# A hybrid encoder layer on eight cores: tiles turned into columns by DMA transposes in place of TensorE transposes with a ScalarE copy

## The chip, the cores and the metric

The kernel runs on the 8 cores of one Trainium2 chip (two dies of four cores). The metric is the device time of the slowest core in microseconds, as the median of several executions. The cores don't talk to each other: each works on half of one of four sequences, 4096 tokens that it owns and 1024 more that its attention windows reach, so 5120 tokens in all.

## What is computed

One layer of a bidirectional encoder: half-step SwiGLU, a mixer of two attention groups, half-step SwiGLU again, a final norm.

```python
D_MODEL, BATCH, SEQ, D_FF = 1024, 4, 8192, 2816

def reference(x, positions, ...):
    cos, sin = rope_tables(positions)
    x = x + 0.5 * swiglu(rms_norm(x, norm_ffn1), w_gate1, w_up1, w_down1)
    x = x + mixer(rms_norm(x, norm_mix), w_in, a_sink, w_out, cos, sin)
    x = x + 0.5 * swiglu(rms_norm(x, norm_ffn2), w_gate2, w_up2, w_down2)
    return rms_norm(x, norm_final)

def mixer(h, w_in, a_sink, w_out, cos, sin):
    proj = h @ w_in                   # 1024 -> 2304: q, k, v of group A and of group B
    ...                               # rotary on q and k
    a_out = banded_attention(aq, ak, av, 128, sink=a_sink)
    # group B: windows (128, 1), (512, 4), (2048, 16), merged by their softmax denominators
    cat = concatenate([a_out, b_out])
    return cat @ w_out
```

## The kernel before

The program has five passes, one after the other, with tensors in HBM between them.

1. `ffn_pass("ffn1")`: 10 tiles of 512 tokens. The weights stay in SBUF in bf16 (loaded and cast on GpSimd's DMA queue). A tile is four blocks of 128 tokens. For each block, `norm_sub(i, s, 0)` loads x (SP's queue), takes the mean square on ScalarE (Square with an accumulated sum, then a square root), the reciprocal on VectorE, and multiplies by it and by the gain on VectorE, which gives the bf16 block `h`. `norm_sub(i, s, 1)` turns it: eight 128x128 transposes on TensorE into PSUM bank 7 and one copy of 128x1024 on ScalarE from there into `hT`, where a tile of 512 tokens stands with its channels on the partitions. `gate_up(i, f)` does 16 matmuls for one of 22 blocks of the hidden dimension, Silu on ScalarE and the product on VectorE; `down_sub(i, s)` does 44 matmuls for 128 tokens, loads x again for the residual add and stores.
2. `phase1b`, the projection: 40 tiles of 128 tokens. `stage_a` loads and normalises, `stage_t` turns (eight transposes, one ScalarE copy), `stage_mm` multiplies by W_in, `stage_c` does the rotary work on VectorE and GpSimd, the casts on ScalarE, and the store.
3. `phase2`, attention. It has transposes of its own on TensorE, which stay.
4. `phase2c`, the merge: 32 tiles of 128 tokens. `stage_a` loads the output of group A (`oas`), the three outputs of group B (`obs`, 780 KB) and x, adds the three and divides, so that `cat` holds both groups side by side; `stage_t` turns `cat`; `stage_mm` multiplies by W_out; `stage_r` adds to x and stores. The weights of the second FFN are loaded ahead of W_out in the same queue.
5. `ffn_pass("ffn2")`: 8 tiles, with the final norm in `down_sub`.

No scheduler orders the work. Each engine runs its instructions in the order in which `pg.op` is called, and waits on semaphores where a tile that it reads or writes was last used by another engine. A DMA that SP issues is such an instruction as well: it waits in SP's order. The order of the calls is written out by hand. In the FFN the blocks of the next tile are normalised and turned in between the gate/up groups of this one; in the projection and the merge the next tile's stages stand around this tile's matmuls:

```python
            for i in range(n_tiles):                       # ffn_pass
                for f in range(NFC):
                    gate_up(i, f)
                    if i + 1 < n_tiles:
                        if f in (1, 6, 11, 16):
                            norm_sub(i + 1, (f - 1) // 5, 0)
                        if f in (5, 10, 15, 20):
                            norm_sub(i + 1, (f - 5) // 5, 1)
...
                if k + 1 < n_sub:                          # phase2c
                    stage_a(k + 1)
                stage_mm(k)
                if k + 1 < n_sub:
                    stage_t(k + 1)
                stage_r(k)
```

The buffers for x, `h`, `cat` and the turned tiles are double (slot k % 2), so a load of tile k + 2 waits until tile k has been used; the load of x in the merge waits until the sum of tile k has been stored from the same buffer.

Of the kernel before, what the change touches and what calls it, by code (L numbers as in the profile page):

```python
# [13 lines left out]
P = 128  # L14
DM = 1024
DFF = 2816
NFC = 22
NDC = 8
# [152 lines left out]
def build_program(cfg):  # L171
# [28 lines left out]
    pg = Prog()  # L200
    _FENCE.clear()
    stack = contextlib.ExitStack()
    with stack:
# [10 lines left out]
        def A16(off, dims, p0=0, n=P):  # L214
            assert off % 2 == 0
            return bass.AP(big16, p0 * ROW16 + off // 2, [[ROW16, n]] + [list(d) for d in dims])
# [7 lines left out]
        def PS16(bank, dims, off=0, p0=0, n=P):  # L224
            return bass.AP(ps16, p0 * 8192 + bank * 1024 + off, [[8192, n]] + [list(d) for d in dims])
# [5 lines left out]
        bankT = [Tile("bank%d" % i) for i in range(8)]  # L231
# [4 lines left out]
        t_const = Tile("const")  # L236
        ident = A16(o_ident, [[1, P]])
# [50 lines left out]
        def ffn_pass(name, n_tiles, wdr, gain_k, src_d, dst_d, final_gain_k=None, src_dep=None, pre=None):  # L288
# [7 lines left out]
            o_h = [sb.alloc(DM * 2) for _ in range(2)]  # L296
# [8 lines left out]
            t_xn = [Tile() for _ in range(2)]; l_xn = [pg.lane() for _ in range(2)]  # L305
            t_xr = [Tile() for _ in range(2)]; l_xr = [pg.lane() for _ in range(2)]
            l_st = [pg.lane() for _ in range(2)]
            t_h = [Tile() for _ in range(2)]
            t_hT = [[Tile() for _ in range(4)] for _ in range(2)]
            t_act = [Tile() for _ in range(NFC)]  # L310
# [5 lines left out]
            def norm_sub(i, s, part):  # L316
                k = i * 4 + s
                sl = k % 2
                hb = i % 2
                if part == 0:  # L320
                    src = DR(src_d, (i * TT + s * P) * DM, [[DM, P], [1, DM]])
                    xa = A32(o_xn[sl], [[1, DM]])
                    pg.op("sp", lambda e: e.dma_start(out=xa, in_=src), writes=[t_xn[sl]], lane=l_xn[sl],
                          extra_deps=([src_dep[k]] if src_dep else ()))
                    col = small_col()
                    ha = A16(o_h[sl], [[1, DM]])
                    ss = rms_stats(xa, t_xn[sl], t_stat, col, ha, t_h[sl])
                    pg.op("dve", lambda e: e.scalar_tensor_tensor(out=ha, in0=xa, scalar=ss, in1=gain_a,
                                                                  op0=ALU.mult, op1=ALU.mult),
                          reads=[t_xn[sl], t_stat, t_gain], writes=[t_h[sl]])  # L330
                else:
                    def tr(e):
                        ins = None
                        for dc in range(NDC):
                            ins = e.transpose(out=PS16(bT, [[1, P]], off=dc * P),
                                              in_=A16(o_h[sl] + dc * P * 2, [[1, P]]), identity=ident)
                        return ins
                    pg.op("pe", tr, reads=[t_h[sl], t_const], writes=[bankT[bT]])
                    dst = A16(o_hT[hb] + s * P * 2, [[TT, NDC], [1, P]])
                    pg.op("act", lambda e: e.copy(out=dst, in_=PS16(bT, [[P, NDC], [1, P]])),  # L340
                          reads=[bankT[bT]], writes=[t_hT[hb][s]])

            def gate_up(i, f):
                hb = i % 2
# [77 lines left out]
        def phase1b(n_sub, x1_stores):  # L422
# [4 lines left out]
            for hf in range(2):  # L427
                src = DR(win_d, hf * 1152, [[INW, P], [P * INW, NDC], [1, 1152]])
                dst = A16(o_win + hf * 1152 * 2, [[INW, NDC], [1, 1152]])
# [12 lines left out]
                  reads=[t_rope], writes=[t_rope])  # L442
# [33 lines left out]
            o_hb = [sb.alloc(DM * 2) for _ in range(2)]  # L476
            o_hT2 = [sb.alloc(NDC * P * 2) for _ in range(2)]
# [11 lines left out]
            bT = 7  # L489
# [3 lines left out]
            def stage_a(k):  # L493
# [8 lines left out]
                                                              op0=ALU.mult, op1=ALU.mult),  # L502
                      reads=[t_xa[sl], t_stat, t_gain], writes=[t_hb[sl]])

            def stage_t(k):
                sl = k % 2

                def tr(e):
                    ins = None
                    for dc in range(NDC):  # L510
                        ins = e.transpose(out=PS16(bT, [[1, P]], off=dc * P),
                                          in_=A16(o_hb[sl] + dc * P * 2, [[1, P]]), identity=ident)
                    return ins
                pg.op("pe", tr, reads=[t_hb[sl], t_const], writes=[bankT[bT]])
                pg.op("act", lambda e: e.copy(out=A16(o_hT2[sl], [[1, NDC * P]]), in_=PS16(bT, [[1, NDC * P]])),  # L515
                      reads=[bankT[bT]], writes=[t_hT2[sl]])

            def stage_mm(k, gis):
                sl = k % 2
# [393 lines left out]
        def phase2c(att_stores, n_sub):  # L913
# [19 lines left out]
            def stage_a(k):  # L933
# [19 lines left out]
                                                       in1=A32(o_rd, [[1, 8], [0, 64]]), op=ALU.mult),  # L953
                      reads=[t_ob3[sl], t_rd], writes=[t_cat[sl]])

            def stage_t(k):
                sl = k % 2

                def tr(e):
                    ins = None  # L960
                    for dc in range(NDC):
                        ins = e.transpose(out=PS16(bT, [[1, P]], off=dc * P),  # L962
                                          in_=A16(o_cat[sl] + dc * P * 2, [[1, P]]), identity=ident)
                    return ins
                pg.op("pe", tr, reads=[t_cat[sl], t_const], writes=[bankT[bT]])
                pg.op("act", lambda e: e.copy(out=A16(o_cT[sl], [[1, NDC * P]]), in_=PS16(bT, [[1, NDC * P]])),  # L966
                      reads=[bankT[bT]], writes=[t_cT[sl]])

            def stage_mm(k):
                sl = k % 2  # L970
# [121 lines left out]
```

How the kernel before makes its waits and increments, by code:

```python
            def body(e):  # L132
                seen = {}
                for o in prog.ops[eng_name]:
                    for d in o.deps:
                        if seen.get(d.dom, 0) >= d.val:
                            continue
                        e.wait_ge(sems[d.dom], d.val)
                        seen[d.dom] = d.val
                    ins = o.fn(e)
                    if o.inc:
                        ins.then_inc(sems[o.dom], 16 if o.is_dma else 1)
```

The softmax here doesn't subtract the row's maximum and nothing guards it: scores larger than these inputs give would overflow.

## Time and profile before

| | |
|---|---|
| median of 3 timed runs | 4010.03 us (4002.93 to 4044.45) |
| profiled execution, slowest core (die 1 at a lower clock) | 4227.3 us |
| profiled execution, core 0 (read here) | 4006.9 us, mean granted clock 0.880 |
| busy share of core 0's span | TensorE 77%, VectorE 34%, ScalarE 30%, GpSimd 11% |
| moved by DMA | 351.01 MB, 88 GB/s over the span |

How to read it: the busy shares are a mean over five passes with different limits, so the passes are read one by one. Times are from the start of core 0's span. The first FFN runs to about 1224 us, the projection from 1283 to 1718, attention to 2607, a wait for W_out to 2731, the merge to 3023, the second FFN from 3059 to the end.

### The profile page before, as it was taken

How to read it: one execution, taken by the hardware profiler on the slowest of the kernel's cores; microseconds unless marked ns; L12 is line 12 of the kernel's file. 1: busy time of each engine (PE TensorE's matmuls, PEld its weight loads, DVE VectorE, ACT ScalarE, POOL GpSimd, SP SyncE). 2: the span in 40 equal slices, each digit the busy share in tenths (PEclk: the TensorE clock that was granted, in tenths of full speed). 3: DMA queues.
4: the chain of work that ended last, by engine and by line, in shares of the span. 5: the costliest groups of instructions: out<-in, count | busy, mean ns of one | idle time of the engine just before them, and what ended most of it. 6: DMA issues, size and time to landing. Idle time of an engine off the chain costs nothing.

```text
span 4227.3 us, 52232 instructions; the slowest of 8 cores (3993.4 to 4227.3 us)
## 1 busy us (share of the span) xinstructions
PE 3356.9 (79%) x17618; PEld 1633.4 (39%) x17618; DVE 1364.2 (32%) x2924; ACT 1207.3 (29%) x2001; POOL 434.5 (10%) x574
## 2 busy tenths in 40 slices
PE   6899999999999779884555555540664999999998
PEld 2344444444444334432434434430221444444443
DVE  2112111211121155553435656650343222222222
ACT  3113212321230022221444545540111333333321
POOL 0000000000000034447100110120000000000000
PEclk9888888888888778896556767775877999999999
DMA  9410111011101243332123343359665011111110
GB/s 175 91 50 26 60 45 50 25 60 45 45 31 40 59 107 105 104 110 73 36 67 105 113 137 110 110 128 157 210 208 181 31 55 60 60 60 60 54 47 30
DMA packets 144357, 351.01 MB, mean 83 GB/s; under 512 B 11680, under 2 KB 55008, under 8 KB 144096
## 3 DMA queue, kind: packets, MB, share of 16 engines
q1 hardware_dynamic: 88064, 196.76, 14.8%
q0 software_dynamic: 56032, 150.91, 13.3%
q8 instruction: 147, 2.41, 0.2%
q14 instruction: 114, 0.93, 0.1%
HBM read 279.90 MB, written 109.31 MB: 92 GB/s over the span
## 4 chain that ended last, share of the span: by engine, by line
PE 62%; DMA 10%; DVE 8%; issue 7%; ACT 5%; POOL 4%; another core or an unknown queue 3%; DVEq 0%; SPq 0%; ACTq 0%; POOLq 0%
PE ps L352 36%; PE ps L382 18%; DMA big<-qkvs 4%; ACT big L783 3%; PE ps L776 3%; DMA big<-obs 2%; POOL big L554 2%; DMA x1s<-big 2%; DVE big L732 1%; ACT big L272 1%; PE ps L813 1%; DVE big L799 1%; PE ps L708 1%; DVE big L542 1%
## 5 line engine op out<-in xcount | busy, mean ns | idle before, releaser
L352 PE MATMUL ps<-big 128*128 128x512 bf16 x6336 | 1534.6, 409 | 10.9 <-DMA big<-w_up 9.4
L352 PEld LDWEIGHTS ps<-big 128*128 128x128 bf16 x6336 | 653.0, 104 | 858.7 <-issue 496.1
L382 PE MATMUL ps<-big 128*128 128x512 bf16 x3168 | 764.9, 409 | 29.8 <-DVE big L363 16.2
L363 DVE TENSOR_TENSOR big<-big,ps 128x512 bf16<-128x512 f32 x396 | 272.5, 688 | 1123.9 <-PE ps L352 1004.6
L361 ACT ACTIVATE big<-ps 128x512 f32<-128x512 f32 x396 | 236.5, 597 | 1244.3 <-PE ps L352 1243.4
L382 PEld LDWEIGHTS ps<-big 128*128 128x128 bf16 x3168 | 326.8, 104 | 467.8 <-issue 289.4
L783 ACT ACTIVATE big<-ps 128x512 bf16<-128x512 f32 (+2 forms) x596 | 355.5, 627 | 266.5 <-PE ps L776 161.9
L526 PE MATMUL ps<-big 128*128 128x512 bf16 (+1 forms) x1600 | 367.7, 395 | 3.4 <-ACT big L515 1.5
L776 PE MATMUL ps<-big 128*128 128x256 bf16 x1232 | 296.0, 340 | 81.9 <-ACT big L783 77.8
L799 DVE TENSOR_TENSOR big<-big 128x512 bf16<-128x512 bf16 (+1 forms) x596 | 230.7, 404 | 345.8 <-ACT big L783 294.1
L389 DVE SCALAR_TENSOR_TENSOR big<-ps,big 128x512 f32<-128x512 f32 x144 | 99.6, 691 | 609.1 <-PE ps L382 607.2
L977 PE MATMUL ps<-big 128*128 128x512 bf16 x512 | 152.8, 466 | 160.6 <-DMA big<-w_out 121.9
L813 PE MATMUL ps<-big 128*128 128x65 bf16 x2464 | 202.7, 217 | 58.7 <-DVE big L851 49.6
L272 ACT ACTIVATE big<-big 128x1024 bf16<-128x1024 f32 x144 | 152.1, 1056 | 305.4 <-DVE big L389 283.6
L708 PE MATMUL ps<-big 128*128 128x128 bf16 x558 | 79.0, 280 | 201.2 <-DMA big<-qkvs 176.3
L526 PEld LDWEIGHTS ps<-big 128*128 128x128 bf16 x1600 | 166.8, 106 | 185.2 <-issue 126.4
L813 PEld LDWEIGHTS ps<-big 128*128 128x128 bf16 x2464 | 179.3, 115 | 114.7 <-issue 76.4
L554 POOL TENSOR_TENSOR big<-big 128x512 bf16<-128x512 f32 (+1 forms) x160 | 157.3, 994 | 220.1 <-DVE big L549 214.5
L399 POOL DMA_DIRECT2D x1s<-big x40 | 21.4, 534 | 1416.0 <-DVE big L389 1416.0
L776 PEld LDWEIGHTS ps<-big 128*128 128x128 bf16 x1232 | 110.9, 115 | 112.8 <-issue 105.2
L977 PEld LDWEIGHTS ps<-big 128*128 128x128 bf16 x512 | 56.8, 115 | 247.3 <-issue 215.8
L966 ACT COPY big<-ps 128x1024 bf16<-128x1024 bf16 x32 | 32.4, 1012 | 389.0 <-PE ps L962 370.8
(75 smaller groups left out, 1931.1 us busy)
## 6 DMA issues: line engine op xcount, KB each, us to landing
big<-x1s SPq DMA_DIRECT2D x136, 512.0 KB, 4.4
big<-x SPq DMA_DIRECT2D x80, 512.0 KB, 5.8
x1s<-big POOLq DMA_DIRECT2D x72, 512.0 KB, 2.9
big<-obs SPq DMA_DIRECT2D x32, 780.0 KB, 7.0
qkvs<-big POOLq DMA_DIRECT2D x40, 611.0 KB, 3.5
obs<-big POOLq DMA_DIRECT2D x75, 260.0 KB, 2.5
out<-big POOLq DMA_DIRECT2D x32, 512.0 KB, 2.9
big<-qkvs SPq DMA_DIRECT2D x5, 2322.0 KB, 11.0
```

The lines of the kernel that those rows point to most:

```text
L272: pg.op("act", lambda e: e.activation(out=junk_ap, in_=x_ap, func=AF.Square, scale=1.0 / 32.0, accum_out=ss), reads=[t_x], writes=[t_stat, ...
L352: ins = e.matmul(out=PS32(bank, [[1, TT]]), lhsT=A16(o_w + (dc * DFF + f * P) * 2, [[1, P]]), rhs=A16(o_hT[hb] + dc * TT * 2, [[1, TT]]), ...
L361: pg.op("act", lambda e: e.activation(out=sg, in_=PS32(bg, [[1, TT]]), func=AF.Silu), reads=[bankT[bg]], writes=[t_sg[f % 2]])
L363: pg.op("dve", lambda e: e.tensor_tensor(out=A16(o_act + f * TT * 2, [[1, TT]]), in0=sg, in1=PS32(bu, [[1, TT]]), op=ALU.mult), reads=[t_s ...
L382: ins = e.matmul(out=PS32(bank, [[1, 512]]), lhsT=A16(o_act + (f * TT + s * P) * 2, [[1, P]]), rhs=A16(o_wd + (f * DM + hf * 512) * 2, [[1 ...
L526: ins = e.matmul(out=PS32(gi, [[1, cw]]), lhsT=A16(o_hT2[sl] + dc * P * 2, [[1, P]]), rhs=A16(o_win + (dc * INW + c0) * 2, [[1, cw]]), sta ...
L554: pg.op("pool", lambda e: e.tensor_tensor(out=A16(o_row[sl] + dst_c * 2, [[64, H], [1, 64]]), in0=tA, in1=A32(o_tB[j], [[64, H], [1, 64]]) ...
L776: ins = e.matmul(out=PS32(sb0, [[1, 2 * P]], off=i * 2 * P), lhsT=A16(o_kT[buf] + (kc * NKB * P + (jb - j0) * P) * 2, [[1, P]]), rhs=A16(o ...
L783: pg.op("act", lambda e: e.activation(out=A16(o_pT[pi], [[1, nb * 2 * P]]), in_=PS32(sb0, [[1, nb * 2 * P]]), func=AF.Exp, scale=0.125), r ...
L799: pg.op(meng, lambda e: e.tensor_tensor(out=pa, in0=pa, in1=ma, op=ALU.mult), reads=[t_pT[pi], t_const], writes=[t_pT[pi]])
L813: ins = e.matmul(out=PS32(bo, [[1, 65]], off=(h % 4) * 65), lhsT=A16(o_pT[pi] + (i * 2 + hi) * P * 2, [[1, P]]), rhs=A16(o_kv[buf] + ((jb ...
L977: ins = e.matmul(out=PS32(bank, [[1, 512]]), lhsT=A16(o_cT[sl] + cc * P * 2, [[1, P]]), rhs=A16(o_wo + (cc * DM + hf * 512) * 2, [[1, 512] ...
```

## The change

In the three places that turn a bf16 tile of 128 tokens x 1024 channels, the eight transposes on TensorE and the copy on ScalarE are replaced by one DMA transpose that SP issues, from SBUF to SBUF. It reads the same tile and writes the same layout. Its place in the program is the same, but it now stands in SP's order, among the loads. Each place has two DMA semaphores, one for each slot.

```diff
@@ ffn_pass, norm_sub part 1
-                    def tr(e):
-                        ins = None
-                        for dc in range(NDC):
-                            ins = e.transpose(out=PS16(bT, [[1, P]], off=dc * P),
-                                              in_=A16(o_h[sl] + dc * P * 2, [[1, P]]), identity=ident)
-                        return ins
-                    pg.op("pe", tr, reads=[t_h[sl], t_const], writes=[bankT[bT]])
                     dst = A16(o_hT[hb] + s * P * 2, [[TT, NDC], [1, P]])
-                    pg.op("act", lambda e: e.copy(out=dst, in_=PS16(bT, [[P, NDC], [1, P]])),
-                          reads=[bankT[bT]], writes=[t_hT[hb][s]])
+                    pg.op("sp", lambda e: e.dma_start_transpose(out=dst, in_=A16(o_h[sl], [[1, DM]])),
+                          reads=[t_h[sl]], writes=[t_hT[hb][s]], lane=l_tr[sl])
@@ phase1b, stage_t (the eight transposes and the copy go in the same way)
+                pg.op("sp", lambda e: e.dma_start_transpose(out=A16(o_hT2[sl], [[P, NDC], [1, P]]),
+                                                            in_=A16(o_hb[sl], [[1, DM]])),
+                      reads=[t_hb[sl]], writes=[t_hT2[sl]], lane=l_tr[sl])
@@ phase2c, stage_t (likewise)
+                pg.op("sp", lambda e: e.dma_start_transpose(out=A16(o_cT[sl], [[P, NDC], [1, P]]),
+                                                            in_=A16(o_cat[sl], [[1, DM]])),
+                      reads=[t_cat[sl]], writes=[t_cT[sl]], lane=l_tr[sl])
```

What it does to the order of the engines, at three places. SP's queue at the end of the merge and the start of the second FFN, before (L935, L938 and L941 are the loads of `oas`, `obs` and x of the last tile, L323 the load of a block for the norm, L373 the loads for the residual add):

```order
L935 DMA big<-oas 128x512
L938 DMA big<-obs 128x3x520
L941 DMA big<-x1s 128x1024
L246 DMA big<-gains 128x1024 x2
L323 DMA big<-x1s 128x1024 x8
L373 DMA big<-x1s 128x1024 x4
```

The same place after the change, from the last tile but one of the merge:

```order
L924 DMA big<-oas 128x512
L927 DMA big<-obs 128x3x520
L930 DMA big<-x1s 128x1024
L949 DMA_TRANSPOSE big<-big 128x8x128
L924 DMA big<-oas 128x512
L927 DMA big<-obs 128x3x520
L930 DMA big<-x1s 128x1024
L949 DMA_TRANSPOSE big<-big 128x8x128
L246 DMA big<-gains 128x1024 x2
L324 DMA big<-x1s 128x1024
L334 DMA_TRANSPOSE big<-big 128x8x128
L324 DMA big<-x1s 128x1024
```

Between the loads of one tile and those of the next there now stands a transpose, and eight loads in a row have become one load, one transpose, and so on.

SP's queue from the end of the first FFN into the projection, before:

```order
L373 DMA big<-x 128x1024 x8
L246 DMA big<-gains 128x1024
L437 DMA big<-pos 128x40
L438 DMA big<-invf 128x32
L497 DMA big<-x1s 128x1024 x40
```

And after:

```order
L367 DMA big<-x 128x1024 x8
L246 DMA big<-gains 128x1024
L431 DMA big<-pos 128x40
L432 DMA big<-invf 128x32
L491 DMA big<-x1s 128x1024
L503 DMA_TRANSPOSE big<-big 128x8x128
L491 DMA big<-x1s 128x1024
L503 DMA_TRANSPOSE big<-big 128x8x128
```

The forty loads of the projection stood alone; now a transpose of the tile before stands ahead of each but the first.

TensorE's order from the last tiles of the first FFN into the projection, before (L335 and L511 are the transposes, L352 gate and up, L382 down, L526 the projection):

```order
L335 MATMUL ps<-big 128x128 x8
L352 MATMUL ps<-big 128x512 x16
L382 MATMUL ps<-big 128x512 x176
L352 MATMUL ps<-big 128x512 x352
L382 MATMUL ps<-big 128x512 x176
L511 MATMUL ps<-big 128x128 x8
L526 MATMUL ps<-big 128x512 x24
L511 MATMUL ps<-big 128x128 x8
L526 MATMUL ps<-big 128x512 x8
L526 MATMUL ps<-big 128x256 x8
```

And after:

```order
L346 MATMUL ps<-big 128x512 x352
L376 MATMUL ps<-big 128x512 x176
L346 MATMUL ps<-big 128x512 x352
L376 MATMUL ps<-big 128x512 x176
L515 MATMUL ps<-big 128x512 x32
L515 MATMUL ps<-big 128x256 x8
```

The transposes are gone from between the matmuls, and the five groups of a projection tile follow each other without one in between.

## Rows read from the trace of the kernel before

**Rows 1.** Spans of the cores: time from first to last instruction, mean granted clock.

```profile
core 0: 4006.9 us, clock 0.880
```

**Rows 2.** Windows by stage, core 0: start and end, length, busy times, granted clock, DMA share.

```profile
41.00:1224.00 1183.00, 1151.73 (x5437) 530.99 (x5548) 257.47 (x370) 306.00 (x437) 20.83 (x39) 0.99 0.22 63
...
1283.00:1718.00 435.00, 355.25 (x1875) 175.46 (x1912) 241.94 (x678) 123.89 (x274) 212.66 (x279) 0.96 0.29 102
...
2731.00:3023.00 292.00, 175.09 (x744) 73.87 (x758) 110.26 (x184) 31.37 (x31) 16.55 (x31) 0.81 0.63 202
...
3059.00:4007.00 948.00, 923.88 (x4359) 425.91 (x4448) 251.74 (x360) 303.79 (x457) 17.03 (x32) 0.99 0.14 51
```

**Rows 3.** Timeline of the projection: start, length, engine, line, operation, count, idle before.

```profile
1412.73 0.41 DVE L542 TENSOR_TENSOR big<-ps,big 128x256 f32<-128x256 f32 x1
...
1413.02 3.61 PE L526 MATMUL ps<-big 128*128 128x512 bf16 x15
...
1415.58 1.07 ACT L272 ACTIVATE big<-big 128x1024 bf16<-128x1024 f32 x1
...
1417.40 1.28 DVE L501 SCALAR_TENSOR_TENSOR big<-big 128x1024 bf16<-128x1024 f32 x1
```

**Rows 4.** Timeline of the merge, and its obs loads in the chain.

```profile
2893.89 0.32 SPq L935 DMA_DIRECT2D big<-oas  x1
2894.30 0.39 SPq L938 DMA_DIRECT2D big<-obs  x1
...
2902.07 0.70 DVE L945 TENSOR_TENSOR big<-big 128x520 f32<-128x520 f32 x1 [7.13 <-DMA big<-obs]
...
2904.05 0.69 DVE L951 TENSOR_TENSOR big<-big 128x512 bf16<-128x512 f32 x1 [0.17 <-DVE big L949]
2904.66 1.48 DVE L989 TENSOR_TENSOR big<-ps,big 128x512 f32<-128x512 f32 x2
...
2912.13 0.32 SPq L941 DMA_DIRECT2D big<-x1s  x1
...
2741.39 7.05 DMA big<-obs
...
3005.54 6.72 DMA big<-obs
```

**Rows 5.** Timeline of TensorE in the first FFN, around eight transposes.

```profile
1017.40 0.61 PE L335 MATMUL ps<-big 128*128 128x128 bf16 x8
1017.84 17.43 PE L352 MATMUL ps<-big 128*128 128x512 bf16 x78
```

**Rows 6.** DMA issues, core 0: count, size, median time to landing.

```profile
big<-x1s SPq DMA_DIRECT2D x136, 512.0 KB, 3.6
big<-x SPq DMA_DIRECT2D x80, 512.0 KB, 5.1
...
big<-obs SPq DMA_DIRECT2D x32, 780.0 KB, 7.2
...
big<-qkvs SPq DMA_DIRECT2D x16, 516.0 KB, 4.0
...
big<-qkvs SPq DMA_DIRECT2D x16, 256.0 KB, 2.8
...
big<-qkvs SPq DMA_DIRECT2D x21, 64.0 KB, 2.4
```

**Rows 7.** Timeline of the first FFN's head, TensorE, and its wait for w_down.

```profile
13.54 1.01 PE L335 MATMUL ps<-big 128*128 128x128 bf16 x8 [13.54 <-DVE big L328]
...
41.36 19.02 PE L352 MATMUL ps<-big 128*128 128x512 bf16 x78 [7.79 <-DMA big<-w_up]
...
PE ps L382 <- DMA big<-w_down: 13.6, 1, 13.6
```

**Rows 8.** Timeline of the second FFN's head, TensorE: first transposes, first matmuls.

```profile
3041.05 1.01 PE L335 MATMUL ps<-big 128*128 128x128 bf16 x8 [18.72 <-DVE big L328]
...
3059.43 3.15 PE L352 MATMUL ps<-big 128*128 128x512 bf16 x7 [1.46 <-ACT big L340]
```

More of the change, by code:

```diff
@@ L307, in ffn_pass @@
             l_st = [pg.lane() for _ in range(2)]
+            l_tr = [pg.lane() for _ in range(2)]
             t_h = [Tile() for _ in range(2)]
@@ L503, in stage_a @@
                       reads=[t_xa[sl], t_stat, t_gain], writes=[t_hb[sl]])
+            l_tr = [pg.lane(), pg.lane()]
             def stage_t(k):
                 sl = k % 2
[L508 to L516, printed above, removed]
+                pg.op("sp", lambda e: e.dma_start_transpose(out=A16(o_hT2[sl], [[P, NDC], [1, P]]),
+                                                            in_=A16(o_hb[sl], [[1, DM]])),
+                      reads=[t_hb[sl]], writes=[t_hT2[sl]], lane=l_tr[sl])
             def stage_mm(k, gis):
@@ L954, in stage_a @@
                       reads=[t_ob3[sl], t_rd], writes=[t_cat[sl]])
+            l_tr = [pg.lane(), pg.lane()]
             def stage_t(k):
                 sl = k % 2
[L959 to L967, printed above, removed]
+                pg.op("sp", lambda e: e.dma_start_transpose(out=A16(o_cT[sl], [[P, NDC], [1, P]]),
+                                                            in_=A16(o_cat[sl], [[1, DM]])),
+                      reads=[t_cat[sl]], writes=[t_cT[sl]], lane=l_tr[sl])
             def stage_mm(k):
```

## The prediction

> **What bounds the kernel now.** First the spans and clocks of the cores. The profiled execution left die 1 at a lower clock, so I read core 0, of the undisturbed die: 4006.9 us [rows 1], 3.1 us under the median of 4010.03 of the three timed runs. The sum below is made against 4006.9 and the 3.1 us are added at its end. A difference under 1% (40 us) is not told from no change here.
>
> Then the table of windows by stage [rows 2]. In both FFN passes TensorE is busy for 97% of the time (1151.73 of 1183 us, 923.88 of 948 us) at a granted clock of 0.99, so nearly all of it at the 2.4 GHz level. There the end is set by TensorE's stream, and every instruction taken out of it counts. The projection pass (1283 to 1718 us) takes 10.9 us for each of its 40 tiles, the merge pass (2731 to 3023 us) about 9.4 us for each of 32. In neither is TensorE the bound: 355 of 435 us and 175 of 292 us.
>
> The timeline of one projection tile shows its loop [rows 3]: Square of tile k+2 on ScalarE starts at 1415.58, the normalisation on VectorE ends at 1417.40 + 1.28 = 1418.68, then VectorE's and GpSimd's rotary work and ScalarE's casts follow, and only after those casts comes the next Square, 10.9 us later. TensorE's transposes, which wait for the normalisation, hang on the side of that loop.
>
> The timeline and the chain of the merge pass show a loop through SP's queue and the DMAs [rows 4]: oas load at 2893.89, obs load at 2894.30, VectorE's sums from 2902.07 (7.1 us idle until the obs data landed) to 2904.05 + 0.69 = 2904.74, residual adds from 2904.66, store, and SP issues the x load that waits for such a store at 2912.13. In the chain the obs loads of every second tile follow each other; fifteen stand there from 2741.39 to 3005.54, so 28 tiles take 264.15 us, 9.43 us each.
>
> **What goes.** Eight transposes sit between two matmul groups: they start at 1017.40 and the next matmul starts at 1017.84 [rows 5], so 0.44 us of TensorE's stream, with no wait ahead of them. Of the 72 calls in the two FFN passes 64 stand inside the loop (9 tiles x 4 and 7 x 4; the first four of each pass stand ahead of it). 64 x 0.44 = **28.2 us less**. The copies from bank 7 on ScalarE go too; ScalarE is busy for 306 of 1183 us and for 31 of 292 us [rows 2] and bounds neither FFN nor merge, so they count nothing. In the projection the copy lies in ScalarE's idle time before the casts: nothing either.
>
> **What comes: two unknown prices.** Each of the 144 calls becomes one DMA transpose of 256 KB from SBUF to SBUF. The trace has none, so I need I, the time for which SP is held by issuing one, and L, from issue to landing.
> I: SP takes 0.39 us for the obs load with its three blocks per partition [rows 4]. If SP has to push the eight 128-column blocks apart, 8 x 0.39 = 3.1 us. I take 2.0, nearer to the eight blocks, since that is what the instruction names.
> L: a 256 KB load lands in 2.8 us, 64 KB in 2.4 us [rows 6]. The low end is 3.0; eight blocks landing one after another would be 8 x 2.4 = 19.2 us. I take I + 2.8 and some wait among other traffic, 5.5 us: like the one DMA, since pieces of one DMA overlap.
>
> **What moves.** The heavier part is SP's order. SP runs its queue in order, and the transpose now stands in it and waits for the normalised tile. Every load behind it starts no earlier. Before, the loads ran up to two tiles ahead.
>
> FFN, inside the loop: the norm of the next 128 rows comes five gate/up groups later (80 matmuls, 17.4 us [rows 5]), and the transposed tile is needed a whole down phase later. A load of 3.6 us [rows 6] plus I and the norm fit in this: **0**. If I passed about 6 us, that cover would end.
> First FFN's head: behind the first transposes (13.54 [rows 7]) three more blocks of 128 rows now take I + 0.2 + load 5.1 [rows 6] + norm 3.1 (1415.58 to 1418.68 [rows 3]) = 10.4 us each in series, with L 36.7 us, to 50.2. The first matmul stood at 41.36, held by w_up, so 8.9 us more; but TensorE waits for w_down later on, 13.6 us [rows 7], and this covers it. **0**.
> Second FFN's head: the first transposes ran at 3041.05 and the first matmul at 3059.43 [rows 8]. After the change each further 128 rows cost I + 0.1 + load 3.6 + 0.1 + norm 3.1 = 8.9 us in series; 3041.05 + 3 x 8.9 + L 5.5 + 0.1 = 3073.4, **13.9 us more**.
> Projection, loop: the load for tile k+2 is now issued behind the transpose of tile k+1. The norm's end is 1418.68 - 10.9 = 1407.8; I + 0.2 + 3.6 later, at 1413.6, the data is there, before Square at 1415.58: hidden while I is under 4.0. The transposed tile must be there early enough for VectorE's rotary step on the fourth bank, at 1412.73 + 10.9 = 1423.6: 32 matmuls at 3.61 / 16 = 0.22 us [rows 3] take 7.1 us, so TensorE must start by 1416.4; L may be 8.4 us. **0** for I = 2.0 and L = 5.5. At its start, once, the second tile's load is no longer ahead: 2.0 + 0.2 + 3.6 + 3.1 - 1.3 = **7.6 us more**.
> Merge, loop: the obs load of tile k+1 stands behind the transpose of tile k, which waits for tile k's sums. One tile is then: oas issue to obs issue 0.41, obs landing O, VectorE's wake-up 0.1, its four steps 2.67 (2902.07 to 2904.74), SP's wake-up 0.1, I: 3.28 + O + I. O was 7.2 us [rows 6], each time with a 512 KB x load just ahead of it in the same queue; now that load comes behind, since it waits for a store. 516 KB land in 4.0 us. Between these I take 6.0, above the middle, as the store of 512 KB and the transpose still run beside it. 3.28 + 6.0 + 2.0 = 11.28 against 9.43: 31 x 1.85 = **57 us more**. L does not bind here: matmuls, adds (7.47 us from 2904.66 to the load that waits for the store at 2912.13) and store fit behind it until L is near 11.
>
> **Sum:** -28.2 + 13.9 + 7.6 + 57 = +50, 4006.9 + 50 + 3.1 = **4060 us**.
>
> **Two rules of the Trainium skill on L.** "VectorE: DVE Perf Modes", The three transpose paths, gives 390 ns for a 128x128 bf16 transpose on TensorE and 1309 ns through the DMA crossbar, and advises TensorE where PSUM may be the target. The trace shows 0.44 us for eight on TensorE, 55 ns each in the stream, so the first figure does not hold in this stream; the second, taken eight times, would be an estimate of 10.5 us for L. "Advanced Engine Details and Errata", X-Bar Transpose (TRN2), says on the contrary that transpose DMAs are as fast as regular ones, which would be the 2.8 us row. The first is the mechanism of rival 2, the second that of rival 1.
>
> **Rivals.**
> 1. *The issue is as cheap as a plain DMA's* (I 0.39, L 3.0, O still 6.0). For it: SP's rows, none above 0.39. Merge 9.67 per tile, +7; head 3041.05 + 3 x 7.3 + 3.1, +6.6; projection start +6; FFN -28.2. 4002 us, no change. It holds up to I near 1.2.
> 2. *The blocks go through one after another.* With L = 10.5 the projection loses (10.5 - 8.4) / 2 per tile, as the way from transpose over matmuls, rotary work and casts back to the next Square spans two tiles: 40 x 1.05 = 42. Merge +57 to +80 (the latter if its matmuls run at the lower clock level), head +19, start +8, FFN -28: 4115 us. With L = 19.2 and I = 3.1: projection +216, merge (19.2 + 3.7 + 7.5 + 0.5) / 2 = 15.4 per tile, +187, head +31, start +9, FFN -28: 4425 us. It decides from L = 8.4 on. For it: the instruction names eight blocks. Against: plain DMAs of many runs show no such series.
> 3. *The merge pass gets faster*, since its obs load no longer stands behind an x load: O 4.7, I 0.39, 8.4 us per tile, -33; with -28.2 + 6.6 + 6: 3961 us, faster. Against: the DMA share is 0.63 there [rows 2], and the store still runs beside the load. It needs I + O under 5.6.
> 4. *The change does not do what it says in the FFN*: the matmul groups wait for the DMA's semaphores as long as the transposes took. Then 28 us do not go: 4088 us.
>
> **How the numbers follow.** Forecast 0.42, its own range 4020 (I 1.2, O 5.6) to 4115 (I 3.1, O 6.5); rival 1 0.27; rival 2 0.20; rival 3 0.06; rival 4 0.05. The range 3985 to 4210 leaves out rival 3 and the upper half of rival 2, some 17 in 100. Faster by over 1% (under 3970) is rival 3: 0.06. Within 1%: rival 1 and the cheap third of the forecast, 0.38. Slower: the rest, 0.56.
>
> **What the profile after would show.** FFN tiles 1.8 us shorter with no new idle time on TensorE (right), or idle time before L346 put down to a transpose (rival 4). SP's rows of the transposes: how long each holds the queue, and the time to landing in the list of DMA issues. In the merge pass, obs loads 11.3 us apart, each directly behind a transpose that waited for VectorE; under 9.5 is rival 1 or 3. In the projection 10.9 us per tile still; more means that I is above 4.0 or L above 8.4. The forecast is wrong first of all if SP is held much longer or shorter than 2 us: every microsecond of I is worth 31 + 3 us, and from 4.0 on 40 us more.

## The result, and the profile after

The changed kernel takes 4106.45 us (median of 4 runs, 4092.69 to 4106.83) against 4008.9 us for the kernel before in the same comparison: a ratio of 1.0231 [1.0194, 1.0267], slower by 93 us (78 to 107) on 4008.9. The traces show one execution each: core 0 of the kernel before, 4006.9 us [rows 1], and of the changed kernel its slowest core, 6, 4091.2 us (the eight lie between 4071.0 and 4091.2). The runs that were timed without a profile are some 14 us longer than this one, so the ledger below accounts for 84 us and not for 93. In some executions of any kernel here one die or both run at a lower granted clock; times, ratios and intervals leave these out, and "one execution" below means that a single other one was left.

I cut each span at events of TensorE: the first matmul with W_down, the end of the first FFN, the first and last matmul of the projection, the first and last of the merge, the first of the second FFN, the end. Columns in us; "head" in the last column but two is the time from the last merge matmul to the second FFN's first.

| | first W_down matmul | rest of FFN 1 | to projection | projection | attention, W_out wait | merge | second head | FFN 2 | span |
|---|---|---|---|---|---|---|---|---|---|
| before, core 0 | 138.0 | 1090.8 | 54.4 | 433.0 | 1014.9 | 291.3 | 37.1 | 947.5 | 4006.9 |
| after, core 6 | 184.5 | 1073.7 | 55.3 | 433.7 | 1012.8 | 347.8 | 48.7 | 934.6 | 4091.2 |
| difference | +46.5 | -17.1 | +0.9 | +0.7 | -2.1 | +56.5 | +11.6 | -12.9 | +84.3 |

The gain of the FFN loops is there (-30.0). Against it stand 114.6 us in the merge and in the two heads, and 46.5 of these are in the head that I had put at nothing.

The windows by stage of the changed kernel, columns as in [rows 2]. In the FFN passes TensorE is busy for 99 and 98% of the time at the 2.4 GHz level (1.00 and 0.99), and ScalarE has lost its copies. In the merge TensorE's busy time hardly grew; the stage grew around it.

```profile
96.00:1238.00 1142.00, 1125.79 (x5188) 507.85 (x5189) 255.30 (x367) 269.67 (x401) 19.77 (x37) 1.00 0.25 65
1312.00:1748.00 436.00, 348.37 (x1600) 160.03 (x1600) 240.67 (x675) 84.53 (x234) 210.61 (x277) 0.92 0.42 127
2762.00:3108.00 346.00, 182.92 (x508) 63.84 (x506) 109.67 (x183) 0.00 (x0) 16.55 (x31) 0.71 0.64 194
3157.00:4091.00 934.00, 915.23 (x4224) 413.08 (x4222) 251.67 (x360) 275.38 (x428) 17.04 (x32) 0.99 0.19 60
```

The two prices that the trace of before did not have are the time for which SP is held by issuing one transpose (I in the prediction) and the time from issue to landing (L). The rows are from the three source lines of the transposes (ns for which SP was held, minimum, median, maximum; then us to landing):

```profile
L334 SPq DMA_TRANSPOSE big<-big x72: 1237/1238/1627, 13.0 to 3912.0; - x72
...
DMA to landing us min/median/max: 3.0/3.1/19.4
...
L503 SPq DMA_TRANSPOSE big<-big x40: 1237/1238/1744, 1310.0 to 1736.0; - x40
...
DMA to landing us min/median/max: 3.0/3.1/3.5
...
L949 SPq DMA_TRANSPOSE big<-big x32: 1237/1238/1581, 2638.2 to 3098.2; - x32
...
DMA to landing us min/median/max: 3.0/3.1/16.0
```

So I is 1.24 us where I took 2.0, and L is 3.1 us where I took 5.5, except for single ones, at most 19.4. That maximum lies in the first FFN's head. SP's queue there, then TensorE's rows (columns as in [rows 3]):

```profile
13.01 1.50 SPq L334 DMA_TRANSPOSE big<-big  x1
14.57 0.56 SPq L324 DMA_DIRECT2D big<-x  x1
36.49 1.63 SPq L334 DMA_TRANSPOSE big<-big  x1
38.23 0.52 SPq L324 DMA_DIRECT2D big<-x  x1
57.94 1.32 SPq L334 DMA_TRANSPOSE big<-big  x1
59.35 0.52 SPq L324 DMA_DIRECT2D big<-x  x1
79.64 1.34 SPq L334 DMA_TRANSPOSE big<-big  x1
...
96.03 33.18 PE L346 MATMUL ps<-big 128*128 128x512 bf16 x144 [96.03 <-DMA big<-big]
135.75 47.60 PE L346 MATMUL ps<-big 128*128 128x512 bf16 x208 [6.54 <-ACT big L355]
184.51 5.77 PE L376 MATMUL ps<-big 128*128 128x512 bf16 x26 [1.16 <-DVE big L357]
```

and the long pieces of the chain of waits in that stretch (start, length, what):

```profile
14.57 18.61 DMA big<-x
...
38.23 16.27 DMA big<-x
...
59.35 16.85 DMA big<-x
...
79.64 16.04 DMA big<-big
...
109.98 20.86 DMA big<-x
```

One block takes 21 to 23.5 us from transpose to transpose, of which 16 to 19 are the load. By 18.8 us GpSimd has queued all ten weight loads, and from then on the DMA engines are over 90% busy. Each of these loads lands 2.4 to 3.6 us after the transpose ahead of it (that of 13.01 lands after 17.7 us, at 30.7; the load at 14.57 + 18.61 = 33.2). The first matmul stands at 96.03 instead of 41.36 [rows 7]. The last row of the chain costs once more: ScalarE has the next tile's Square ahead of a Silu, waits there for x, and TensorE waits 6.54 us for that Silu. The wait for w_down, 13.6 us before [rows 7], is gone: 54.7 + 6.5 - 13.6 = 47.6, against 46.5 in the table.

One tile of the merge, to be held beside [rows 4]:

```profile
2883.47 0.69 DVE L940 TENSOR_TENSOR big<-big 128x512 bf16<-128x512 f32 x1 [0.24 <-DVE big L938]
...
2884.29 1.24 SPq L949 DMA_TRANSPOSE big<-big  x1
2885.62 0.53 SPq L924 DMA_DIRECT2D big<-oas  x1
...
2886.24 0.40 SPq L927 DMA_DIRECT2D big<-obs  x1
...
2892.61 0.70 DVE L934 TENSOR_TENSOR big<-big 128x520 f32<-128x520 f32 x1 [7.05 <-DMA big<-obs]
...
2895.49 1.24 SPq L949 DMA_TRANSPOSE big<-big  x1
```

The loop is the one that was forecast: sums end, transpose, oas, obs, VectorE idle for 7.05 us, sums. One tile takes 11.2 us here. The second head has the same pattern, transposes 8.4 to 8.8 us apart:

```profile
3127.13 1.24 SPq L334 DMA_TRANSPOSE big<-big  x1
3128.42 0.58 SPq L324 DMA_DIRECT2D big<-x1s  x1
3135.68 1.24 SPq L334 DMA_TRANSPOSE big<-big  x1
...
3152.88 1.24 SPq L334 DMA_TRANSPOSE big<-big  x1
...
3156.57 4.00 PE L346 MATMUL ps<-big 128*128 128x512 bf16 x9 [48.69 <-DMA big<-big]
```

### The profile page after: what moved, and what is told of

Same layout as the page of the kernel before. It is cut to its first block, busy times and chain, and to the rows that moved or that the text cites. A ratio compares the mean times of both kernels' runs of the same rounds, so it can differ in the third digit from the quotient of the medians.

```text
span 4091.2 us, 50396 instructions; the slowest of 8 cores (4071.0 to 4091.2 us)
## 1 busy us (share of the span) xinstructions
PE 3067.8 (75%) x16466; PEld 1508.6 (37%) x16466; DVE 1364.3 (33%) x2924; ACT 1062.4 (26%) x1857; POOL 434.1 (11%) x574
## 2 busy tenths in 40 slices
DMA packets 296415, 388.65 MB, mean 95 GB/s; under 512 B 163744, under 2 KB 207072, under 8 KB 296160
## 4 chain that ended last, share of the span: by engine, by line
PE 57%; DMA 13%; DVE 9%; issue 6%; ACT 6%; POOL 3%; another core or an unknown queue 3%; SPq 2%; DVEq 0%; ACTq 0%; POOLq 0%
PE ps L346 33%; PE ps L376 17%; DMA big<-qkvs 5%; DMA big<-obs 4%; ACT big L772 3%; PE ps L765 3%; POOL big L543 2%; DMA big<-x 2%; PE ps L515 1%; ACT big L272 1%; PE ps L802 1%; DVE big L721 1%; DMA big<-big 1%; PE ps L697 1%
## 5 line engine op out<-in xcount | busy, mean ns | idle before, releaser
L346 PE MATMUL ps<-big 128*128 128x512 bf16 x6336 | 1377.6, 380 | 151.3 <-DMA big<-big 144.7
L346 PEld LDWEIGHTS ps<-big 128*128 128x128 bf16 x6336 | 621.4, 98 | 904.4 <-issue 161.4
L376 PE MATMUL ps<-big 128*128 128x512 bf16 x3168 | 686.6, 379 | 17.4 <-DVE big L357 17.4
L376 PEld LDWEIGHTS ps<-big 128*128 128x128 bf16 x3168 | 308.7, 98 | 395.3 <-issue 25.8
L515 PE MATMUL ps<-big 128*128 128x512 bf16 (+1 forms) x1600 | 348.4, 380 | 140.6 <-DMA big<-big 128.7
L961 PE MATMUL ps<-big 128*128 128x512 bf16 x512 | 184.9, 541 | 298.9 <-DMA big<-big 163.0
L272 ACT ACTIVATE big<-big 128x1024 bf16<-128x1024 f32 x144 | 152.0, 1056 | 883.5 <-issue 499.1
L515 PEld LDWEIGHTS ps<-big 128*128 128x128 bf16 x1600 | 160.0, 102 | 329.2 <-issue 197.6
L802 PEld LDWEIGHTS ps<-big 128*128 128x128 bf16 x2464 | 180.1, 116 | 116.7 <-issue 77.9
L961 PEld LDWEIGHTS ps<-big 128*128 128x128 bf16 x512 | 64.6, 130 | 418.9 <-issue 405.7
L277 DVE RECIPROCAL big<-big 128x1 f32<-128x1 f32 x144 | 23.6, 164 | 392.5 <-ACT big L275 375.8
L765 PEld LDWEIGHTS ps<-big 128*128 128x128 bf16 x1232 | 111.2, 115 | 113.1 <-issue 104.7
```

What stands on the lines that cost most here:

```text
L272: pg.op("act", lambda e: e.activation(out=junk_ap, in_=x_ap, func=AF.Square, scale=1.0 / 32.0, accum_out=ss), reads=[t_x], writes=[t_stat, ...
L346: ins = e.matmul(out=PS32(bank, [[1, TT]]), lhsT=A16(o_w + (dc * DFF + f * P) * 2, [[1, P]]), rhs=A16(o_hT[hb] + dc * TT * 2, [[1, TT]]), ...
L376: ins = e.matmul(out=PS32(bank, [[1, 512]]), lhsT=A16(o_act + (f * TT + s * P) * 2, [[1, P]]), rhs=A16(o_wd + (f * DM + hf * 512) * 2, [[1 ...
L515: ins = e.matmul(out=PS32(gi, [[1, cw]]), lhsT=A16(o_hT2[sl] + dc * P * 2, [[1, P]]), rhs=A16(o_win + (dc * INW + c0) * 2, [[1, cw]]), sta ...
L765: ins = e.matmul(out=PS32(sb0, [[1, 2 * P]], off=i * 2 * P), lhsT=A16(o_kT[buf] + (kc * NKB * P + (jb - j0) * P) * 2, [[1, P]]), rhs=A16(o ...
L802: ins = e.matmul(out=PS32(bo, [[1, 65]], off=(h % 4) * 65), lhsT=A16(o_pT[pi] + (i * 2 + hi) * P * 2, [[1, P]]), rhs=A16(o_kv[buf] + ((jb ...
```

## The experiments

The theory, A where an expectation says so: the transposes gain in the FFN loops, cost nothing in the projection, and lose in the two heads and the merge because SP runs in order and holds the next loads behind a waiting transpose. Against it stand, in turn, that the transposes' own price is what counts, or the order alone, or their traffic. Stage lengths below are medians over the eight cores; those of before are 137.8, 289.7 and 37.2 us for the first W_down matmul, the merge and the second head, 1090.6 and 947.3 us for the FFN passes. Diffs are against the kernel before unless they say otherwise.

**Where the loss sits: one place at a time.** DMA transposes only in the FFN loops, only in the two heads, only in the merge, and all of them issued by ScalarE's queue instead of SP's.

```diff
 # e1_ffn_loop_only; e2_heads_only has "i == 0"; e3_merge_only changes stage_t of phase2c alone
+                elif i > 0:
+                    dst = A16(o_hT[hb] + s * P * 2, [[TT, NDC], [1, P]])
+                    pg.op("sp", lambda e: e.dma_start_transpose(out=dst, in_=A16(o_h[sl], [[1, DM]])),
+                          reads=[t_h[sl]], writes=[t_hT[hb][s]], lane=l_tr[sl])
                 else:                       # eight TensorE transposes and the copy, as before
 # e4_all_from_scalar, against the changed kernel, in all three places
-                    pg.op("sp", lambda e: e.dma_start_transpose(...
+                    pg.op("act", lambda e: e.dma_start_transpose(...
```

> DMA transposes only for the 64 FFN blocks inside the tile loops; the first tile of each FFN pass, the projection and the merge keep TensorE transposes. Theory A (the loss comes from SP's order: loads held behind a transpose that waits, in the two heads and in the merge): here nothing that bounds is held, so only the gain is left, 64 x 0.44 = 28 us less, about 3981 us (3970 to 3995). Theory B (the DMA transposes themselves cost time, by their traffic and their hold on SP): no gain or a loss also here, 4005 us or more.

> DMA transposes only for the first tile of each FFN pass (eight blocks in all), the rest on TensorE. Theory A: the first FFN's first down matmul comes about 46 us later than before (184 against 138 us from the start), the second FFN starts 12 us later after the merge, so about 4068 us (4050 to 4080). The prediction on record had the first head at 0 and the second at 14 us: 4023 us. Theory B: eight transposes of 3 us each cost no more than some 25 us, under 4035 us.

> DMA transposes only in the merge pass. Theory A: the merge takes 11.1 us for a tile in place of 9.4, 31 x 1.75 = 54 us more, so about 4064 us (4050 to 4080). If the loss of the changed kernel were all in the heads, 4010 to 4025 us.

> All 144 DMA transposes as in the changed kernel, but issued from ScalarE's queue in place of SP's, where the copy from PSUM stood. Theory A: SP's loads run ahead as in the kernel before, so the merge is back at about 9.4 us for a tile, the second head loses at most 6 us, the first head 10 to 25 us, since its transposes still share the DMA engines with the weights; with 28 us less in the FFN loops about 4000 us (3980 to 4020). Theory B: the same transposes cost the same, 4080 us or more.

| | ratio to before | first W_down matmul | FFN 1, FFN 2 | merge | second head |
|---|---|---|---|---|---|
| loops only | 0.9947 [0.9923, 0.9971] | 139.6 | 1073.7, 934.2 | 287.3 | 37.4 |
| heads only | 1.0124 [1.0084, 1.0165] | 178.0 | 1088.3, 946.9 | 288.3 | 47.2 |
| merge only | 1.0147 [1.0098, 1.0195] | 135.6 | 1090.2, 946.7 | 351.2 | 38.9 |
| all, from ScalarE | 1.0042 [1.0007, 1.0076] | 145.8 | 1073.7, 934.3 | 328.9 | 39.3 |

The stages add: each place alone shows in its own stage nearly what it shows in the full change (178.0 against 184.5 us for the first W_down matmul: the full change turns the second tile's blocks among the weight loads too, and the wait of 6.54 us for a Silu is not in the trace of the heads alone). With the projection alone (1.0000, below) the separate changes add up to +2.2%, against +2.3% for the full one. The first kernel is slightly faster than the kernel before (its interval lies below 1) and has the lowest ratio of this study. Its loops gain 16.9 + 13.1 = 30 us, its time only 21: in the profiled execution the first FFN took 1101 us on cores 4 and 5, against 1073.7 on the six others. Between 200 and 500 us of the profiled execution core 5 (first row) had no more waits than core 0 (second), but a granted clock of 0.94 instead of 1.00:

```profile
200.00:500.00 300.00, 298.12 (x1304) 131.21 (x1303) 67.52 (x97) 77.68 (x115) 4.26 (x8) 0.94 0.23 58
...
200.00:500.00 300.00, 295.75 (x1349) 134.33 (x1375) 70.09 (x101) 77.68 (x115) 4.81 (x9) 1.00 0.22 61
```

With the transposes out of SP's way the heads are nearly mended (145.8 and 39.3). In the first head the transposes themselves are no faster, but the loads of x, now in a queue without them, land in 8.3 to 11.2 us, where they took 16 to 19 us behind a transpose in the same queue. These are the four loads and four transposes that core 0 issued between 13 and 50 us:

```profile
L324 SPq DMA_DIRECT2D big<-x x4: 328/328/328, 13.2 to 47.6; - x4
...
DMA to landing us min/median/max: 8.3/9.4/11.2
...
L334 ACTq DMA_TRANSPOSE big<-big x4: 1513/3254/11631, 13.2 to 47.6; - x4
...
DMA to landing us min/median/max: 18.2/19.7/26.4
```

But the merge keeps 328.9 - 289.7 = 39 us, which is why the time missed the expectation. Its transposes now land in 7.1 us (core 0), beside loads that were issued ahead of them. They have come onto the chain of waits of that stage: on core 0 it is obs loads (29%), stores (18%), landing of transposes (18%) and matmuls (16%), where the full change (core 6) has obs loads (58%), SP's hold (11%) and VectorE's steps, and no landing of a transpose.

```profile
L949 ACTq DMA_TRANSPOSE big<-big x32: 1247/1249/4040, 2588.0 to 3022.7; - x32
...
DMA to landing us min/median/max: 5.0/7.1/21.2
```

**Does the projection hide it, and where does its cover end?** First the transposes of the projection alone; then, on top of the kernel before, four of them per tile, three into buffers that nobody reads, so that SP is held for 5.4 us: past the 4.0 us that the prediction gave as the end of the cover.

```diff
 # e5_projection_only: stage_t of phase1b as in the change; e10_projection_four adds behind it
+                for j in range(3):
+                    pg.op("sp", lambda e, j=j: e.dma_start_transpose(out=A16(o_scr[j], [[P, NDC], [1, P]]),
+                                                                     in_=A16(o_hb[sl], [[1, DM]])),
+                          reads=[t_hb[sl]], writes=[t_scr[j]], lane=l_scr[j])
```

> DMA transposes only in the projection pass. By the prediction on record the loop hides them (I under 4.0 us, L under 8.4 us; the profile of the changed kernel shows 1.24 and 3.1 us), and by that profile the pass took 433.7 us in place of 433.0: within 5 us of the kernel before. If the longer distance between transposed tile and matmul or the lost load distance cost something there, 10 us or more.

> DMA transposes in the projection alone, each issued four times (three into scratch tiles that nobody reads), so SP is held for 4 x 1.33 = 5.3 us per tile. The prediction on record put the end of the cover at 4.0 us: beyond it the x load comes late for the next Square, 1.3 to 1.5 us per tile, 40 tiles: the pass grows from 433 to some 490 us (465 to 550 if the copies also delay the load in the DMA engines). If the pass hides more than that, it stays at 433 us.

One transpose: ratio 1.0000 [0.9983, 1.0017], the pass 436.5 us against 432.6, within the 5 us that I had expected. Four: 1.0274 [1.022, 1.0328], the projection 544.0 us instead of 432.6. SP's rows on core 1, and the Square that now waits for the load:

```profile
1407.39 1.22 SPq L510 DMA_TRANSPOSE big<-big  x1
...
1408.71 3.95 SPq L514 DMA_TRANSPOSE big<-big  x3
...
1412.75 0.52 SPq L498 DMA_DIRECT2D big<-x1s  x1
...
1416.94 1.06 ACT L272 ACTIVATE big<-big 128x1024 bf16<-128x1024 f32 x1 [1.54 <-DMA big<-x1s]
```

So with SP held for 5.4 us (1407.39 to 1412.75) the loop goes through SP and the load behind it, 13.1 us from one tile's first transpose to the next (1407.39 to 1420.50). The cover ends somewhere between 1.24 and 5.4 us; that it ends at 4.0 was not measured. The size was under-expected (some 490 us): 111 us over 40 tiles is 2.8 each, twice the part of 5.4 that lies beyond 4.0.

**The merge: the order, or the transpose?** TensorE transposes as before, but the oas load waits for the sums of the tile before, so that SP's queue has the order of the changed kernel and no DMA transpose. Then the reverse: DMA transposes, with the oas and obs loads of tile k + 2 issued ahead of the transpose of tile k + 1. Then the second of these with the projection and the FFN loops changed as well.

```diff
 # e6_order_only (last_cat: VectorE's last operation on the tile before)
-                      writes=[t_cat[sl]], lane=l_cat[sl], extra_deps=att_stores)
+                      writes=[t_cat[sl]], lane=l_cat[sl], extra_deps=att_stores + last_cat)
 # e7_merge_loads_ahead, against stage_a of the changed merge (load_oo: its oas and obs loads); e8 adds the loops of e1 and the projection
+            load_oo(0); load_x(0); load_oo(1); load_x(1)
...
+                if k + 2 < n_sub:
+                    load_oo(k + 2)
                 if k + 1 < n_sub:
                     stage_t(k + 1)
                 stage_r(k)
+                if k + 2 < n_sub:
+                    load_x(k + 2)
```

> TensorE transposes everywhere as before; only SP's order in the merge is that of the changed kernel: the oas load of the next tile (and the obs and x loads behind it) waits until VectorE has finished cat of this tile. Theory A1 (the order alone makes the merge slower, whatever turns the tile): the merge stays at 11 us for a tile, about 4064 us. Theory A2 (the order costs little, since the obs load then lands about as soon; what costs is that SP is held for 1.24 us by each transpose and issues the next two loads more slowly behind it): 3.3 + 6.2 = 9.5 us for a tile, about 4012 us (4003 to 4025).

> DMA transposes in the merge only, but with the oas and obs loads of tile k+2 written ahead of the transpose of tile k+1 in SP's order, and the x load behind the adds of tile k. Theory A (loads held behind a waiting transpose): the merge comes back to 9.4 to 9.8 us for a tile, 4008 to 4025 us. If the transposes cost the merge by their traffic or their landing time, it stays at 10.5 us or more, 4045 us and up.

> The changed kernel with two places mended: the first tile of each FFN pass is turned on TensorE again, and in the merge the oas and obs loads stand ahead of the transpose. Theory A: the FFN gain of 28 us stays, the merge loses under 12 us: 3982 to 3995 us, close to the kernel with DMA transposes in the FFN loops alone. If either mend fails, 4010 us or more.

Order only: the merge 320.5 us, 10.3 us per tile, obs landing 7.1 us; one execution of 4039.44 us, so no interval. This is half of the loss, +31 of +57, and lies between the two expectations. Loads ahead: merge 316.3 us, 4041.83 us (one execution), and the 9.4 to 9.8 us per tile that I expected were missed. SP's hold no longer delays the loads, but the transpose lands behind them, like those from ScalarE:

```profile
L966 SPq DMA_TRANSPOSE big<-big x32: 1237/1540/5255, 2610.2 to 3044.0; - x32
...
DMA to landing us min/median/max: 5.0/7.3/22.2
```

The third kernel: 1.0016 [1.0003, 1.0029], first W_down matmul 141.1, merge 319.0; 3982 to 3995 us was expected and missed. The heads are mended, the merge isn't: its cost moves from the loads to the transpose. The chain of the merge with the loads ahead (core 0) is 38% landing of transposes, 27% matmuls, 18% stores and only 2.5% obs loads. In this edit the x load of tile k + 2, which waits for the store of tile k, stands ahead of the transpose of tile k + 2, so that landing, matmuls, adds and store follow each other and SP waits again. Whether another order of the x load would hide the transposes was not tried.

**The merge: what is one more transpose worth?** The changed merge with a second transpose of the same tile into a buffer that nobody reads, FFN and projection as before.

```diff
 # e9_merge_twice: behind the first transpose in stage_t of the changed merge
+                pg.op("sp", lambda e: e.dma_start_transpose(out=A16(o_scr, [[P, NDC], [1, P]]),
+                                                            in_=A16(o_cat[sl], [[1, DM]])),
+                      reads=[t_cat[sl]], writes=[t_scr], lane=l_scr)
```

> As the kernel with DMA transposes in the merge alone, with each transpose issued a second time into a scratch tile that nobody reads. If SP's hold on each transpose (1.24 us and a tenth) is on the path, the merge grows by another 31 x 1.35 = 42 us over the single transpose's 351 us, to about 393 us, some 4100 us in all. If only the order of the queue counted, it stays near 351 us and 4064 us.

The merge takes 392.6 us instead of 351.2, as expected (one execution of 4122.85 us): 41.4 / 31 = 1.34 us per tile, which is SP's hold of the second transpose and the step to the next row, 1.38 us in these (core 0):

```profile
2880.27 1.24 SPq L961 DMA_TRANSPOSE big<-big  x1
2881.59 1.28 SPq L964 DMA_TRANSPOSE big<-big  x1
2882.97 0.56 SPq L936 DMA_DIRECT2D big<-oas  x1
```

**The first head: order, or transposes?** The TensorE transposes as before, but the load of a block in the first tile waits until the block before it is normalised: SP's order without the DMA transposes.

```diff
 # e11_head_order_only (last_h: VectorE's normalisation of the block before)
-                          extra_deps=([src_dep[k]] if src_dep else ()))
+                          extra_deps=([src_dep[k]] if src_dep else last_h if i == 0 else ()))
```

> TensorE transposes everywhere as before; only in the head of the first FFN the x load of a block waits until the block before it has been normalised, as in the changed kernel. If the order makes the loss there (loads of 16 us each behind the weights, in series), the first down matmul moves from 138 to about 168 us (the last transposes' own landing of 16 us under the weights is not in it), some 4038 us in all. If it is the transposes' landing alone that makes it, under 145 us.

The first W_down matmul stays at 138.4 us (4008.63 us, one execution). My expectation of 168 was wrong. TensorE's rows of core 0:

```profile
13.08 1.01 PE L336 MATMUL ps<-big 128*128 128x128 bf16 x8 [13.08 <-DVE big L329]
27.16 1.01 PE L336 MATMUL ps<-big 128*128 128x128 bf16 x8 [13.07 <-DVE big L329]
...
50.82 1.01 PE L336 MATMUL ps<-big 128*128 128x128 bf16 x8 [10.52 <-DVE big L329]
53.29 7.08 PE L353 MATMUL ps<-big 128*128 128x512 bf16 x20 [1.46 <-ACT big L341]
```

A block every 11.5 to 14 us, the first matmul 12 us late (53.29), and the wait for w_down covers it, just as the prediction had it. The loads land in 8.6 us here (median of six), in the same weight traffic in which they took 16 to 21 behind a transpose. So the order alone costs nothing here; it is the transposes in the queue that make the loads late, as the run from ScalarE's queue shows from the other side.

**The FFN loops: is a second transpose hidden too?** The kernel with the loops alone, with each loop transpose done a second time into a buffer whose data nobody uses.

```diff
+                    pg.op("sp", lambda e: e.dma_start_transpose(out=A16(o_junk2, [[P, NDC], [1, P]]), in_=A16(o_h[sl], [[1, DM]])),
+                          reads=[t_h[sl]], writes=[t_junk2], lane=l_scr)
```

> As the kernel with DMA transposes in the FFN loops alone, with each issued a second time into a scratch tile that nobody reads. If the loops hide them, no change against it: FFN passes of 1073.7 us (behind the first tile) and 934.2 us, 3975 to 4000 us in all. If SP's hold is on the path there, 64 x 1.3 = 83 us more.

Ratio 0.9955 [0.9936, 0.9975], the FFN passes 1073.7 and 934.7 us as with one: hidden altogether in the loops. Only the first W_down matmul moves, from 139.6 to 156.7, because the second tile's blocks are turned while the weights still load. On core 0 SP was held for 12.52 us by one transpose, the load behind it landed at 122.1 us, and TensorE waited 21.38 us on that account (ScalarE has a Square ahead of the Silu again):

```profile
88.53 12.52 SPq L337 DMA_TRANSPOSE big<-big  x1
...
127.08 29.63 PE L360 MATMUL ps<-big 128*128 128x512 bf16 x128 [21.38 <-ACT big L369]
```

## Why the prediction was right or wrong

Slower was right, and 4106 us lies within the range. The forecast of 4060 us is 46 us short, and that this is so near to the 46.5 us of the first head is chance: in the ledger the sum of +50 falls 34 us short of +84 (46.5 more in the first head, 12 less in all other terms), and the other 12 us are between the profiled execution and the timed runs. One step is to blame.

**"First FFN's head ... 0" failed**: +46.5 us. The mechanism was named (blocks in series, cover by the wait for w_down), and the run with the order alone shows that mechanism and that cover. What failed are its sizes, 5.1 us for a load and 5.5 us for L: in this stretch the loads took 16 to 21 and the transposes 15 to 19 us. 41.4 + 8.9 became 96.0, and 13.6 us of cover don't reach that far. The 5.1 us is a median over a whole pass [rows 6]; in the first 60 us of the trace of before, beside the weight loads, it is 8.4 us:

```profile
big<-x SPq DMA_DIRECT2D x7, 512.0 KB, 8.4
```

That alone would not have mended the forecast: 13.54 + 3 x (1.24 + 0.2 + 8.4 + 3.1) + 3.1 is about 55, 14 us late, and the cover takes nearly all of it. What was missing is that a transpose is slow beside the weight loads, and that a load behind it in the same queue lands only after it. The second is shown: loads landed 2.4 to 3.6 us after the transpose ahead of them, in 8.6 us without transposes, and in 8.3 to 11.2 us with the transposes in ScalarE's queue. Why a transpose is five times as slow beside the weight loads was not taken apart.

- **Merge, +57, came as +56.5, by luck in the sizes: they offset each other.** The period of 11.28 came as 11.2: I is 1.33 with the step to oas and not 2.0; oas to obs is 0.62 and not 0.41; obs to sums 6.37 where O + 0.1 was 6.1; the four steps 2.75 and not 2.67, then 0.13 to the next transpose. That I is on the path is shown (1.34 us per extra transpose); that the order costs about half is shown by the run with the order alone (+31, one execution). The two don't add up exactly, 31 + 41 against 57: with the order alone an obs load lands in 7.1 us, in the changed kernel in 6.1 (medians). With I = 1.24 and O = 6.0 alone the sum would have been +34.
- **FFN, -28.2, came as -30.0**, hidden even when doubled. Rival 4 is out.
- **Second head, +13.9, came as +11.6**: steps of 8.6 us instead of 8.9 (I), and L 3.1 instead of 5.5.
- **Projection loop 0: right**, 1.0000 alone, and the cover does end: with SP held for 5.4 us the pass is 111 us longer. **Projection start, +7.6, did not come**: +0.9 and +0.7 on the two stretches around it. I had not asked what else the first tiles wait for there.
- **The rivals.** I lies at the end of rival 1's condition (1.2), but its 4002 us needed the merge at 9.67 us per tile. Rival 2's L above 8.4 occurs only beside other traffic: "VectorE: DVE Perf Modes" of the Trainium skill, The three transpose paths, would make eight blocks an estimate of 10.5 us, and alone they landed in 3.1. "Advanced Engine Details and Errata" of the Trainium skill, X-Bar Transpose (TRN2), has them as fast as regular DMAs: the trace agrees where they run alone (3.1 against 2.8 [rows 6], both 256 KB), not beside the weight loads (15 to 19 against 8.6 for a load of 512 KB). Rival 3 did not happen; no kernel here had a merge faster by more than 6 us.

## What to carry to other kernels

A transpose moved from TensorE to a DMA queue was free where its consumer is a whole phase away, and even a second one was; it is dear where the next loads stand behind it in an in-order queue, since there its wait and its 1.24 us of issue join the loop, and beside heavy traffic its landing too. Size each step by a duration from its own stretch, and where the trace has none, as for a transpose beside the weight loads, let the range say so: 5.5 us was assumed in the head, and it took 16. Changing only the loops (64 of 144 calls) turned +2.3% into -0.5%.

## What the runs showed of the hardware

- One 128x1024 bf16 transpose held SP for 1.24 us (ScalarE's queue for 1.25) and landed in 3.1 us with nothing ahead of it, in 7.1 to 7.3 us beside or behind the merge's loads, and in 15 to 19 us beside the weight loads (18 to 26 us from ScalarE's queue).
- The hold itself can grow while an earlier transpose is still under way beside the weight loads: to 12.52 us on SP and 11.6 us on ScalarE's queue in the first head. Without that traffic a second transpose right behind the first held SP for 1.28 us.
- A load in the same queue as the transposes landed after the one ahead of it (16 to 21 us beside the weight loads); in the other queue it landed before it (8.3 to 11.2 us against 18 to 26).
- A transpose is many small packets: the kernel's packets under 512 bytes rose from 11680 to 163744, 1056 for each of the 144.
- A load issued right behind a transpose held SP for 0.5 us instead of the 0.32 of the same load elsewhere.
